# Attention's queries turned four at a time in pairs of heads, and split into high and low parts behind the turn

### What does this kernel compute?

```python
qa = rms_norm(qa.reshape(*lead, KV_HEADS, GQA_GROUP, HEAD_DIM), q_norm_w)     # 2 x 4 heads of 64
...
s = jnp.einsum('bnqhgd,bnchd->bnhgqc', q, k) * (HEAD_DIM ** -0.5)            # query block 128; keys: 16 meta, 128 before, 128 own
s = jnp.where(mask, s, NEG_BIG)
prob = softmax(concatenate([s, sink_col]))[..., :-1]
o = jnp.einsum('bnhgqc,bnchd->bnqhgd', prob, v)
...
att = o.reshape(*lead, ATT_WIDTH) * silu(ga)
```

### What does the change do?

The normed queries are now stored with head g of the first key head beside head g of the second, so that 128 columns of q_nat hold a pair of heads, unsplit. TensorE turns four such blocks, once for a tile, at the start of the iteration. For each half of the 128 rows ScalarE copies four turned heads into QT's high part (rounded to fp32r), and VectorE then subtracts this from the bank and writes the low part into the other 64 rows of QT. For one key head the high part thus lies in rows 0 to 63 and the low in 64 to 127, for the other the reverse; the keys, which hold the same values in both halves, and the matmuls of the scores stay as they were. VectorE's rounding (q_split), GpSimd's subtraction (q_rest) and the buffer QS are gone. ScalarE places the queries ahead of copying the gate, and VectorE subtracts ahead of the gate's first step, in the loop and in the last two tiles. The scores of a tile wait for all of its queries. The buffers of squares no longer lie over QS, and ScalarE's waits for the turn ahead of the squares are gone.

```diff
-        squares = Region(nc, "a_", sb.at, REST)
-        sq_q = squares("sq_q", [P, HW])
-        sq_k = squares("sq_k", [P, KVH * HD])
-        QS = sb("qs", [P, AH, 2, HD], F32R)
+        sq_q = sb("sq_q", [P, HW])
+        sq_k = sb("sq_k", [P, KVH * HD])
...
-        QT = sb("qt", [P, AH, P], F32R)
+        QT = sb("qt", [P, AH // KVH, KVH, P], F32R)
...
@@ gpsimd @@
             def q_weight(t):
 
                 pool.wait_ge(q_normed, t.n + 1)
-                if isinstance(t.n, int) and t.n == 0:
-                    by_group = q_nat[:, :].rearrange("p (x g d) -> p x g d", x=KVH, d=HD)
-                    side_by_side = G[1][:, :].rearrange("p (g x d) -> p x g d", x=KVH, d=HD)
-                    weight = qnw[:, :].unsqueeze(1).unsqueeze(1).to_broadcast([P, KVH, AH // KVH, HD])
-                    pool.tensor_tensor(side_by_side, by_group, weight, ALU.mult).then_inc(q_done, 1)
-                    return
-                pool.tensor_tensor(heads(q_nat[:, :]), heads(q_nat[:, :]), qnw[:, :].unsqueeze(1).to_broadcast([P, AH, HD]),
+                weighted = G[1] if isinstance(t.n, int) and t.n == 0 else q_nat
+                pool.tensor_tensor(heads(weighted[:, :]), heads(q_nat[:, :]), qnw[:, :].unsqueeze(1).to_broadcast([P, AH, HD]),
                                    ALU.mult).then_inc(q_done, 1)
-            def q_rest(t):
-                pool.wait_ge(q_high, t.n)
-                pool.tensor_tensor(QS[:, :, 1, :].bitcast(F32), heads(q_nat[:, :]), QS[:, :, 0, :].bitcast(F32),
-                                   ALU.subtract).then_inc(q_low, 1)
...
@@ scalar @@
-            def place_q(t, a):
-                act.wait_ge(q_turned, 2 * (t.n - 1) + a + 1)
+            def place_q(t):
+                act.wait_ge(q_turned, t.n)
                 wait(act, scored, 4 * (t.n - 1))
-                act.activation(QT[:, 4 * a:4 * a + 4, :].rearrange("p h t -> p (h t)"), bank_t[:, :], ACT.Copy).then_inc(q_placed, 1)
+                for kv in range(KVH):
+                    rows = slice(kv * HD, (kv + 1) * HD)
+                    act.activation(QT[rows, :, kv, :], bank_t[rows, :].rearrange("p (g t) -> p g t", g=G_HEADS),
+                                   ACT.Copy).then_inc(q_high, 1)
...
+                place_q(t0)
                 gate(t0)
-                place_q(t0, 0)
                 place_p(last, 3)
-                place_q(t0, 1)
                 exps(t0, 0)
...
@@ vector @@
             def q_norm(t):
                 dve.wait_ge(q_rstd, t.n + 1)
-                wait(dve, q_low, t.n - 1)
+                wait(dve, q_turned, t.n - 1)
                 if isinstance(t.n, int) and t.n == 1:
                     dve.wait_ge(q_done, 1)
-                dve.tensor_tensor(heads(q_nat[:, :]), heads(q_bank(t)[:, :]), qrstd[:, :].unsqueeze(2).to_broadcast([P, AH, HD]),
+                by_head = qrstd[:, :].rearrange("p (x g) -> p x g", x=KVH).unsqueeze(3).to_broadcast([P, KVH, G_HEADS, HD])
+                dve.tensor_tensor(q_nat[:, :].rearrange("p (g x d) -> p x g d", x=KVH, d=HD),
+                                  q_bank(t)[:, :].rearrange("p (x g d) -> p x g d", x=KVH, d=HD), by_head,
                                   ALU.mult).then_inc(q_normed, 1)
 
-            def q_split(t):
-                dve.wait_ge(q_done, t.n + 1)
-                wait(dve, q_turned, 2 * (t.n - 1))
-                dve.tensor_copy(QS[:, :, 0, :], heads(q_nat[:, :])).then_inc(q_high, 1)
+            def q_rest(t):
+                for kv in range(KVH):
+                    high, low = slice(kv * HD, (kv + 1) * HD), slice((1 - kv) * HD, (2 - kv) * HD)
+                    dve.wait_ge(q_high, 2 * (t.n - 1) + kv + 1)
+                    dve.tensor_tensor(QT[low, :, kv, :], bank_t[high, :].rearrange("p (g t) -> p g t", g=G_HEADS),
+                                      QT[high, :, kv, :].bitcast(F32), ALU.subtract).then_inc(q_placed, 1)
...
             def iteration(t0, t1, t2, last, mask, tail=True, ahead=True, more=True):
                 if tail:
                     denominators(last)
+                q_rest(t0)
                 gate_plus(t0)
...
                 gate_recip(t0, 3)
-                if ahead:
-                    q_split(t1)
                 gate_mul(t0)
...
             denominators(t0)
+            q_rest(end)
             gate_plus(end)
...
@@ tensor @@
-            def turn_q(t, a):
-                pe.wait_ge(q_low, t.n) if isinstance(t.n, int) else pe.wait_ge(q_low, t.n)
-                for i in range(4):
-                    ins = pe.transpose(bank_t[:, i * P:(i + 1) * P],
-                                       QS[:, head(2 * a + i // 2, i % 2), :, :].rearrange("p a d -> p (a d)").bitcast(F32), ident[:, :])
+            def turn_q(t):
+                pe.wait_ge(q_done, t.n + 1)
+                for g in range(G_HEADS):
+                    ins = pe.transpose(bank_t[:, g * P:(g + 1) * P], q_nat[:, g * P:(g + 1) * P], ident[:, :])
                 ins.then_inc(q_turned, 1)
 
             def scores(t, j):
 
-                pe.wait_ge(q_placed, 2 * (t.n - 1) + j // 2 + 1)
+                pe.wait_ge(q_placed, 2 * t.n)
                 pe.wait_ge(k_placed, t.n + 1)
                 wait(pe, m_ready, 4 * (t.n - 1) + j)
                 for kv in range(KVH):
-                    q = QT[:, 2 * j + kv, :]
+                    q = QT[:, j, kv, :]
                     pe.matmul(sc[:, kv, 0:KEYS], q, KTS[:, kv, 0, :], start=True, stop=False)
...
                 pe.wait_ge(q_normed, t0.n + 1)
                 pe.wait_ge(h_loaded[t1.slot], 32 * (t1.half + 1))
+                pe.wait_ge(k_placed, t0.n + 1)
+                turn_q(t0)
                 project(t1, kv_bank(t1), 0, range(0, 4))
-                pe.wait_ge(k_placed, t0.n + 1)
-                turn_q(t0, 0)
                 turn_p(last, 3)
                 project(t1, kv_bank(t1), 0, range(4, 8)).then_inc(kv_proj, 1)
-                pe.wait_ge(q_placed, 2 * t0.n - 1)
-                turn_q(t0, 1)
                 scores(t0, 0)
                 values(last, 1)
                 pe.wait_ge(g_copied, t0.n + 1)
...
             turn_k(end)
             turn_p(t0, 3)
             pe.wait_ge(k_placed, end.n + 1)
-            turn_q(end, 0)
+            turn_q(end)
             yield
             values(t0, 1)
-            pe.wait_ge(q_placed, 2 * end.n - 1)
-            turn_q(end, 1)
             scores(end, 0)
             yield
             turn_o(t0)
```

More of the change, by code:

```diff
@@ L1234, in attention_stage @@
         KS = sb("ks", [P, KVH, 4, HD], F32R)
-        squares = Region(nc, "a_", sb.at, REST)
-        sq_q = squares("sq_q", [P, HW])
-        sq_k = squares("sq_k", [P, KVH * HD])
-        QS = sb("qs", [P, AH, 2, HD], F32R)
+        sq_q = sb("sq_q", [P, HW])
+        sq_k = sb("sq_k", [P, KVH * HD])
+        sb = Region(nc, "a_", sb.at + 4 * (HW - KVH * HD), REST)
         KTS = sb("kts", [P, KVH, 2, KEYS], F32R)
-        QT = sb("qt", [P, AH, P], F32R)
+        QT = sb("qt", [P, AH // KVH, KVH, P], F32R)
         V = [sb(f"v{i}", [P, KVH * HD]) for i in range(2)]
@@ L1289, in attention_stage @@
         k_squared, k_stat, k_rstd, k_normed, k_split = (sem("k_" + x) for x in ("squared", "stat", "rstd", "normed", "split"))
-        q_squared, q_stat, q_rstd, q_normed, q_done, q_high, q_low = (sem("q_" + x) for x in
-            ("squared", "stat", "rstd", "normed", "done", "high", "low"))
+        q_squared, q_stat, q_rstd, q_normed, q_done, q_high = (sem("q_" + x) for x in
+            ("squared", "stat", "rstd", "normed", "done", "high"))
         v_copied, v_placed, k_turned, k_placed, q_turned, q_placed = (sem(x) for x in
@@ L1490, in gpsimd @@
             yield
-            q_rest(tile(0, 1))
             def iteration(t0, t1, t2, last, tail=True, ahead=True, more=True):
@@ L1500, in iteration @@
                     q_weight(t1)
-                    q_rest(t1)
             iteration(tile(0, 1), tile(0, 2), tile(0, 3), None, tail=False)
@@ L1516, in keys_values @@
                 wait(act, k_stat, 2 * t.n - 1)
-                wait(act, q_turned, 2 * (t.n - 1))
                 act.activation(sq_k[:, :], kv_bank(t)[:, 0:P], ACT.Square).then_inc(k_squared, 1)
@@ L1615, in scalar @@
             gate(tile(0, 1))
-            place_q(tile(0, 1), 0)
+            place_q(tile(0, 1))
             act.wait_ge(s_step, 3)
@@ L1677, in scalar @@
             place_p(t0, 3)
-            place_q(end, 0)
+            place_q(end)
             gate(end)
             copy_o(t0)
-            place_q(end, 1)
             yield
@@ L1838, in vector @@
             yield
-            q_split(tile(0, 1))
             dve.wait_ge(sq_turned, 1)
@@ L1859, in vector @@
             dve.tensor_tensor(s_in[:, :], s_sink[:, :], s_m[:, :], ALU.add).then_inc(s_step, 1)
+            q_rest(tile(0, 1))
             dve.wait_ge(s_exped, 1)
@@ L1951, in vector @@
             gate_recip(t0, 3)
-            q_split(end)
             gate_mul(t0)
             denominators(t0)
+            q_rest(end)
```

(4 more changed lines are left out.)

### What does the profiler show before the change?

One profiled execution on the slowest core, in us unless ns is written; L12 is line 12 of the kernel. 1 busy time (PEld: TensorE's weight loads), 2 busy tenths in 40 slices (PEclk: granted clock), 3 DMA queues, 4 the chain that ended last, 5 costly groups with the idle time before them and its releaser, 6 DMA issues.

```text
span 1121.4 us, 25807 instructions
## 1 busy us (share of the span) xinstructions
PE 1096.6 (98%) x9341; PEld 907.3 (81%) x9341; DVE 712.1 (63%) x1857; ACT 441.6 (39%) x1265; POOL 358.6 (32%) x420
## 2 busy tenths in 40 slices
PE   5999999999999999999999999999999999999998
PEld 4877888888888888888877888888888887788887
DVE  6867666666666766666965666556665766754453
ACT  6621212222222222214325556555666665532330
POOL 0013333333333333333532232223322336532331
PEclk9999999999999999999999999999999999999999
DMA  6742011111111111015524411111121134534431
GB/s 201 244 149 97 33 63 65 65 65 56 65 65 65 65 65 54 21 49 195 179 67 142 172 56 65 66 47 56 49 84 49 57 124 145 178 133 152 161 120 76
DMA packets 49390, 108.32 MB, mean 97 GB/s; under 512 B 5088, under 2 KB 17888, under 8 KB 49312
## 3 DMA queue, kind: packets, MB, share of 16 engines
q1 hardware_dynamic: 49328, 107.51, 27.2%
HBM read 70.23 MB, written 38.26 MB: 97 GB/s over the span
## 4 chain that ended last, share of the span: by engine, by line
PE 90%; DVE 4%; DMA 3%; issue 1%; ACT 1%; POOL 0%; SPq 0%; DVEq 0%; ACTq 0%
PE h_bank_a L967 5%; PE h_bank_b L967 5%; PE h_bank_b L969 5%; PE h_bank_a L969 5%; PE h_bank_a L968 5%; PE h_bank_b L968 5%; PE o_bank L2714 5%; PE o_bank L2716 5%; PE o_bank L2715 5%; PE h_bank_t L953 3%; PE a_bank_b L1984 3%; PE a_bank_b L1986 3%; PE a_bank_b L1985 3%; PE a_bank_a L1984 3%; PE a_bank_a L1986 3%; PE a_bank_a L1985 3%
## 5 line engine op out<-in xcount | busy, mean ns | idle before, releaser
L1767 DVE CUSTOM_DVE_ANT_0 a_sm<-a_sc,a_hidden,a_neg_sink 128x272 f32<-128x272 f32 x128 | 57.7, 489 | 81.3 <-PE a_sc L2013 80.9
L967 PE MATMUL h_bank_b<-h_w_hi,h_h_hi 128*128 128x512 f32 x256 | 106.3, 415 | 1.2 <-DVE h_g L617 1.2
L967 PE MATMUL h_bank_a<-h_w_hi,h_h_hi 128*128 128x512 f32 x256 | 103.1, 403 | 0.4 <-DVE h_h_lo L598 0.4
L969 PE MATMUL h_bank_b<-h_w_hi,h_h_lo 128*128 128x512 f32 x256 | 101.0, 394 | 0.0
L968 PE MATMUL h_bank_b<-h_w_lo,h_h_hi 128*128 128x512 f32 x256 | 100.2, 392 | 0.0
L969 PE MATMUL h_bank_a<-h_w_hi,h_h_lo 128*128 128x512 f32 x256 | 99.9, 390 | 0.0
L968 PE MATMUL h_bank_a<-h_w_lo,h_h_hi 128*128 128x512 f32 x256 | 99.9, 390 | 0.0
L1984 PE MATMUL a_bank_a<-a_w_hi,a_h_hi 128*128 128x512 f32 (+1 forms) x208 | 77.3, 372 | 0.3 <-DMA a_h_lo<-h_split 0.3
L1564 ACT ACTIVATE a_prb<-a_sm,a_neg_m 128x256 f32<-128x256 f32 x128 | 64.2, 502 | 28.1 <-DVE a_neg_m L1767 26.2
L1984 PE MATMUL a_bank_b<-a_w_hi,a_h_hi 128*128 128x512 f32 (+1 forms) x200 | 74.9, 375 | 0.0
L1986 PE MATMUL a_bank_a<-a_w_hi,a_h_lo 128*128 128x512 f32 (+1 forms) x208 | 73.5, 354 | 0.0
(11 more groups left out here) (336 smaller groups left out, 3017.0 us busy)
## 6 DMA issues: line engine op xcount, KB each, us to landing
h_split<-h_h_hi SPq DMA_DIRECT2D x17, 512.0 KB, 3.1
h_split<-h_h_lo SPq DMA_DIRECT2D x17, 512.0 KB, 3.9
a_h_hi<-h_split SPq DMA_DIRECT2D x17, 512.0 KB, 3.5
a_h_lo<-h_split SPq DMA_DIRECT2D x17, 512.0 KB, 4.4
h_x<-x_prompt SPq DMA_DIRECT2D x16, 512.0 KB, 3.4
o_m<-mixed SPq DMA_DIRECT2D x16, 512.0 KB, 4.1
o_x<-x_prompt SPq DMA_DIRECT2D x16, 512.0 KB, 4.2
y_prompt<-o_x SPq DMA_DIRECT2D x16, 512.0 KB, 2.6
```

The lines of the kernel that those rows point to most:

```text
L967: pe.matmul(out[:, :], h_hi[t.slot][:, k, :], hi, start=(k == 0), stop=False)
L969: ins = pe.matmul(out[:, :], h_lo[t.slot][:, k, :], hi, start=False, stop=(k == KT - 1))
L1767: ins = dve.tensor_tensor_reduce(SM[j % 2][:, i, :], sc[:, i, 0:KEYS], hidden[:, mask, :], -SCALE, neg_sink[:, h:h + 1], ALU.add, ALU.min, ...
```

### What were the times without the change?

| | before |
|---|---|
| median of three runs | 1121.36 us |
| the profiled execution's own time | 1123.83 us |
| its span | 1121.4 us |
| TensorE busy | 1096.6 us (98%) |
| VectorE busy | 712.1 us (63%) |
| ScalarE busy | 441.6 us (39%) |
| GpSimd busy | 358.6 us (32%) |
| granted TensorE clock, mean | 0.995 |
| a tile of attention in the loop (715.65 to 738.40) | 22.75 us, TensorE busy for all of it |

### What did the forecast say?

TensorE was taken to set the pace in attention; 16 x 0.43 = 6.9 us for transpose groups plus 0.5 us in the last tile made 7.4 us off, predicting 1114.0 us, between 1111.8 and 1117.0 us.

### Did it help?

The kernel needs nearly the same time, 0.30% less.

| | before | after |
|---|---|---|
| median of nine runs | 1123.45 us (1120.24 to 1126.17) | 1120.20 us (1116.60 to 1120.58) |
| span of the profiled execution | 1121.4 us | 1118.2 us |
| its own time | 1123.83 us | 1119.97 us |
| TensorE busy, matmuls | 1096.6 us, 9341 | 1093.1 us, 9277 |
| VectorE busy | 712.1 us | 722.1 us |

The kernel is faster by about 3.3 us: the ratio of the times is 0.9970, with a 95% interval of 0.9959 to 0.9981. That is less than half of the 7.4 us of the prediction.

A forecast was written before the change was run, and what follows sets the result against it.

The forecast's parts named there:

- the one on the slack: Loop tile: ScalarE's copies end near 722.4 us, VectorE's subtractions near 723.2, scores start near 724.4; some 1.2 us spare.
- The prediction's own case against itself: Copy-subtract chain 2 us longer per tile: TensorE waits 0.8 us in each of 16, about 1126.8 us; slower given 0.03.
- What a group of transposes costs: Query turns on TensorE: one group of two goes in 16 tiles, at 0.43 us of queue each, 6.9 us.
- The last tile's wait for GpSimd: Last tile: the turn no longer waits for the split and GpSimd's subtraction, giving back 0.5 us of 0.7 us.

### Why was the prediction wrong?

The kernel gained 3.3 us by the first comparison, where 7.4 us were forecast; the time of 1120.2 us lies above the range, which ended at 1117.0.

**The main cause: VectorE's subtraction of the queries came to stand behind the output stage's weight splits in five written-out tiles, and TensorE waited for it.** Of the 17 tiles, 2 to 9 run in a loop; the later ones are written out in the code, so that the output stage's preparation can be put between them. In each of tiles 11 to 15 VectorE first subtracts three or four pieces of the output weights (1.9 to 2.5 us), then makes the denominators, then the queries' low part. Before the change nothing in that queue was urgent at this point: the queries had been rounded by VectorE ahead of those pieces and subtracted by GpSimd. After the change the scores waited 0.2 to 0.8 us at a time, and five periods of a tile there took 114.84 us instead of the 111.75 us that the loop's period of 22.35 us gives: 3.09 us lost. With the weight splits moved to a place where VectorE had idle time, the stretch from the start of attention's tiles to the kernel's end fell by a further 2.9 us (from 538.4 to 535.5 us); the same move on the kernel before changed nothing (ratio of the times 1.0000, 0.9985 to 1.0014). With the splits left in place and the subtraction put ahead of the denominators alone, some 0.55 us earlier, the same stretch fell by 2.6 us.

The Trainium skill, "Perfetto Trace Analysis", section "Tensor Engine Instruction (MATMUL, LD_WEIGHTS)", says that ScalarE, VectorE and GpSimd take their instructions strictly first in, first out. By that rule a ready subtraction can't pass the weight pieces, and the trace agrees: in tile 11 its input was there near 809.95 us, and it started at 810.86, when the last piece and the denominators were through.

**The step that failed** was the one on the slack: the prediction followed ScalarE's two copies and VectorE's two subtractions to an end near 723.2 us, and concluded that "the scores would start near 724.4, so some 1.2 us are spare". It was worked out for one tile of the loop and then taken to hold in all 16. For the loop it was right: the turn came 1.4 us earlier in its tile, the subtraction ended at 721.29 us and the scores started at 722.46, 1.17 us later. In five of the written-out tiles the 1.9 to 2.5 us of weight pieces used it up. A list of waits says where TensorE waits now, and not how little room is left where it doesn't. The prediction's own case against itself did name the right mechanism (the chain of copies and subtractions running late, so that TensorE waits), but for other reasons, waits between engines or a gate that slips, and in all 16 tiles, at 12.8 us; it was five tiles and 3.1 us.

**What a group of transposes costs** was forecast as 0.43 us of TensorE's queue, from start to start, for a group of four whose own durations are 272 ns each. The period in the loop fell by 0.41 us (22.76 to 22.35). That term was right. The same page of the Trainium skill, in the same section, says that the end of a TensorE instruction is reported by a model and not observed; so a sum of reported durations is to be distrusted. Here it would mislead: the transposes of a group start 0.11 us apart while each is reported as 0.272 us long, so the 64 that went have 64 x 0.272 = 17.4 us of duration, and gave 6.6 us (16 x 0.41) of queue at most.

**The first tile of the loop**, tile 2, was not looked at. There the turn of the queries came right behind the turn of the keys, with no projection in between, and both use one bank. TensorE waited 0.79 us, which the profile puts down to "issue"; the code has it wait there for ScalarE to empty the bank (its copy ran from 605.66 to 606.25, and the turn started at 606.35):

```profile
604.97 0.60 PE L1981 MATMUL a_bank_t<-c_ident,a_ks 128*128 128x128 f32 x4
605.66 0.59 ACT L1533 ACTIVATE a_kts<-a_bank_t 128x512 fp32r<-128x512 f32 x1
606.35 0.63 PE L1988 MATMUL a_bank_t<-c_ident,a_q_nat 128*128 128x128 f32 x4 [0.79 <-issue]
```

The scores then waited 0.19 us for the subtraction. In exchange a wait of 0.50 us for ScalarE's exponentials, which the kernel before had in this tile, is gone. In sum that tile lost about 0.16 us where 0.41 was to be gained, some 0.6 us less. That the long wait is the bank's was read from the code and the times; it was not tested by a run. The tile before this one gained 0.66 us instead of 0.41; why is open.

**The last tile's wait for GpSimd** (0.7 us) was forecast to give back 0.5 us, beside the group of 0.43. The pause ahead of that turn did shrink by 0.52 us (0.14 us of a wait is left, and ScalarE's copy of the keys out of the same bank ended just ahead of the turn). But from the turn to the next matmul it was 0.75 us where it had been 0.56, and the group that went was worth 0.35 us here. The period up to the last tile fell by 0.66 us, about 0.25 less than the two terms together.

The parts add up: 7.4 us forecast, less 3.1 us in tiles 11 to 15, 0.6 us in tile 2, 0.3 us for 16 groups at 0.41 instead of 0.43 us and 0.25 us in the last tile, and 0.25 us more than forecast in tile 1, are 3.4 us, where 3.3 were measured. Besides, the forecast started from 1121.36 us, the median of three runs of the kernel before; with nine runs it was 1123.45 us, so the full 7.4 us would have come out near 1116, inside the range.

### What carries over to other kernels?

When a change moves work from an engine off the path onto one whose queue also serves another stage, work out the slack in each kind of tile, and above all where the tiles are written out to make room for a guest; the loop is only the easiest one to read. Read what stands ahead of the moved instruction in its new queue: here an input that was ready near 809.95 us was taken up at 810.86. Once the path is fixed in its order, compare two traces from a common mark, stretch by stretch: here two traces of one kernel agreed to 0.1 us behind the mark, while the times of whole runs scatter by 3 to 7 us.

### What did the runs show that was not expected?

In two traces of the changed kernel the periods of attention agree within 0.02 us, but the time to reach that stage doesn't. The mark is the turn of the samples' queries, which stands ahead of attention's tiles. The mark lay at 576.51 us in one profiled execution of the changed kernel and at 579.82 in another, and at 581.90 with the weight splits moved, though the instructions ahead of the mark are the same; the last of these had the shortest way from the mark to the end but one of the longer spans (1117.4 us). Part of it is TensorE's clock in the first 100 us. The same stretches of two executions (us; busy time and count of TensorE's matmuls and weight loads, VectorE, ScalarE and GpSimd; granted clock, DMA share, GB/s), the changed kernel run again, then the one with the splits moved:

```profile
50.00:60.00 10.00, 9.99 (x55) 7.95 (x54) 8.52 (x21) 2.00 (x4) 1.96 (x2) 0.83 0.73 247
60.00:80.00 20.00, 19.85 (x128) 16.22 (x127) 12.29 (x40) 5.40 (x16) 1.64 (x2) 1.00 0.49 144
```

```profile
50.00:60.00 10.00, 8.70 (x47) 6.95 (x46) 8.72 (x21) 2.19 (x4) 1.95 (x2) 0.85 0.75 257
60.00:80.00 20.00, 19.78 (x114) 15.87 (x115) 9.04 (x28) 2.28 (x4) 0.00 (x0) 0.82 0.49 142
```

A granted clock of 0.82 over 20 us is a mix of the 2.4 and the 1.2 GHz level, and costs 0.18 x 20 = 3.6 us there while TensorE is busy throughout; the two executions reached the mark 5.4 us apart. What decides how long the lower level lasts was not tested. A subtraction over 64 partitions (0.69 us) costs VectorE no less than one over 128 (0.68 us for the output stage's, out of a bank as well), and a copy over 64 partitions (0.59 us) costs ScalarE as much as one over 128 (0.60 us before). So ScalarE's busy time stayed at 441.6 us though it now copies half as many values into QT.
